# Constant matmuls on TensorE in the waits of three norms, in an eight-core hybrid diffusion backbone

## The chip, the cores and the metric

One Trainium2 chip, all eight cores. Every core runs the same program on its own eight columns of the latent grid; no core waits for another. The metric is device microseconds of the slowest core.

## The reference

Two layers over 512 latent tokens (8 rows by 64 columns) and 256 context tokens, width 1024, all in float32.

```python
for i in range(DEPTH):                      # DEPTH = 2
    h = modulate(rmsnorm(x, norm1_g[i]), sh1, sc1)
    # layer 0: short gated convolution, layer 1: neighbourhood attention,
    # latent queries read a window of latent keys and all context keys
    ...
    x = x + gt1 * y
    x = x + gt2 * squared_relu_mlp(modulate(rmsnorm(x, norm2_g[i]), sh2, sc2), mlp_w1[i], mlp_w2[i])
    # layer 0 does the same for the context tokens; layer 1 doesn't
return rmsnorm(x, final_g)
```

`rmsnorm` divides each token by the root of its mean square; `modulate` multiplies by a conditioned scale and adds a conditioned shift. Five norms follow one another: number 0 ahead of the convolution, 1 ahead of the first MLP, 2 ahead of the attention, 3 ahead of the second MLP, 4 the last one.

## The kernel before

**Tiles.** Channels lie on the 128 partitions, in KT = 8 tiles. A core keeps the latent columns that its queries can see, so layer 0 works on TOK = 440 tokens (184 latent, 256 context; 456 with the halo of the convolution), and the part of layer 1 behind the keys and values on its NQ = 64 queries. A weight of 128 x 1024 elements (512 KB) is a unit; `UNITS` of them are read in one fixed order.

**Split products.** In layer 0 and for the keys and values a product of two float32 matrices is made of three passes in the fp32r form: activations and weights are each split into a high part and a rest (`h_hi`, `h_lo`, `g_hi`, `g_lo`, `w_hi`, `w_lo`). `narrow_units` (L675, matmuls at L686) makes 24 matmuls of 128x440 for a unit: 8 k-tiles, three passes each. `v_unit` (L691, matmuls at L703) makes the values. From the queries on, the products are plain float32 with 512-column matmuls (`wide_unit`, L707, matmuls at L712), and each such matmul leaves two records in the trace; a sum of two stacked halves is turned back by `unstack` (L718).

**Order.** Every engine walks the same hand-written list `EVENTS` (`schedule()`), and waits on semaphores for what it needs. PSUM has 8 banks; `bank_plan()` gives each result a bank by the same list, and `claim(use)` (L590) waits until the result that last held the bank was read. Bank 6 holds the mean squares (`ms`), bank 7 the inverse roots spread over all partitions (`inv`); both are used by nothing else between the norms of layer 0.

**Norms 1 and 2** (all tokens). ScalarE squares the last k-tile of `x_kept` after VectorE has added the last unit's result to it (`residual`, L1186). On TensorE `mean_squares(n)` (L643) first sums what was already added up (`square_sums`, L649), then waits for the last squares (`sq_done`) and adds them (L653). ScalarE takes the root (L856), VectorE the reciprocal and puts it on diagonals (`inv_diagonals`, L1095). `inverse_rows(n)` (L657) waits for these (`diag_done`) and spreads them with matmuls against ones (L663). VectorE then makes `normed` (L1128), ScalarE `h_hi` (L866), VectorE `h_lo` (L1137), k-tile by k-tile. The next product follows on TensorE: after norm 1 a pair of MLP units whose matmuls are interleaved, so that each k-tile feeds six matmuls (`narrow_units` with two units, waiting on `hh_done` and `hl_done` for each k-tile); after norm 2 the values, 24 matmuls of 110x512 for a unit of two k-tiles.

**Norm 3** (64 queries). `unstack` sums the attention's output (L718), VectorE adds it to the queries' stream, ScalarE squares, VectorE adds the squares pairwise, and `norm_queries(n)` on TensorE (L667) waits for `sums_done` and sums over partitions (L672); root, reciprocal, scale and shift follow on ScalarE and VectorE, and then the units of the second MLP. Norm 4 has the same form and ends the kernel.

**Loads.** SyncE issues all weight loads in order (`load(u)`, L494). A unit goes to the place that comes free first; the places in the space of `h`, `w` (30 loads in layer 1) wait for the last unit of the keys (`units_done` at `U_OUT`), most others for the unit that held the place. The second MLP has 64 units.

Of the kernel before, what the change touches and what calls it, by code (L numbers as in the profile page):

```python
# [166 lines left out]
NCONST = P + NQ + LK  # L167
# [107 lines left out]
def build(nc, wts, adas, xh, xk, params, consts, rpb, out):  # L275
# [56 lines left out]
    def fixed(name, shape, dt=F32):  # L332
        nonlocal w
        t = at(name, shape, dt, w)
        w += (int(np.prod(shape[1:])) + 7) // 8 * 8
        return t

    CO = fixed("consts", [P, NCONST])
    PAR = fixed("params", [P, NPAR])
    ONES = fixed("ones", [P, P])  # L340
# [26 lines left out]
    with ExitStack() as es:  # L367
        PS = es.enter_context(nc.psum_tensor("ps", [P, 8, 512], F32))
# [38 lines left out]
        def bank(use):  # L407
            return PS[:, PLAN[use][0], :]

        def freed(use):  # L410

            _, engine, count, _ = PLAN[use]
            return FREE[engine], count
# [28 lines left out]
        def tokens(n):  # L442

            return (LH, TOKH, TWH) if n == 0 else (LK, TOK, TW)
# [144 lines left out]
        def _(pe):  # L589
            def claim(use):  # L590

                before = PLAN[use][3]
                if before is not None:
                    pe.wait_ge(*freed(before))
                return bank(use)

            def start():
# [15 lines left out]

                scale_tile(0)
                mean_squares(0)
                scale_tile(1)
                inverse_rows(0)
                dsts = [claim(("unit", u)) for u in range(FIRST)]

                def products(k, split, act_, us):  # L620
                    for u in us:
                        last = k == KT - 1 and split is WL
                        mm = pe.matmul(dsts[u][:, 0:TOKH], narrow(split, u)[:, k, :], act_[:, k, :],  # L623
                                       start=(k == 0 and split is WH and act_ is HH), stop=last)
                        if last:
                            mm.then_inc(units_done, 1)

                for what, k, *us in START_STEPS:
# [9 lines left out]
                    else:  # L638
                        for u in us:
                            wait_split(pe, u)  # L640
                        products(k, WL, HH, us)

            def mean_squares(n):  # L643

                _, tok, width = tokens(n)
                dst = claim(("ms", n))
                pe.wait_ge(ss_done, 6 * n + 6)
                for t in range(TT):
                    pe.matmul(dst[0:width, t:t + 1], SS[:, t * width:(t + 1) * width], ONES[:, 0:1],  # L649
                              start=(t == 0), stop=False, skip_group_check=True)  # L650
                pe.wait_ge(sq_done, KT * n + KT)
                for t in range(TT):
                    mm = pe.matmul(dst[0:width, t:t + 1], SQ[:, 1, t * width:(t + 1) * width], ONES[:, 0:1],  # L653
                                   start=False, stop=True, skip_group_check=True)
                mm.then_inc(ms_done, 1)

            def inverse_rows(n):  # L657

                width = tokens(n)[2]
                dst = claim(("inv", n))  # L660
                pe.wait_ge(diag_done, n + 1)
                for t in range(TT):
                    mm = pe.matmul(dst[:, t * width:(t + 1) * width], ONES[0:width, :], DI[0:width, t * width:(t + 1) * width],  # L663
                                   start=True, stop=True, skip_group_check=True)
                mm.then_inc(inv_done, 1)

            def norm_queries(n):  # L667

                dst = claim(("ms", n))
                pe.wait_ge(sums_done, 2 * (n - 3) + 2)  # L670
                for k in range(KT // 4):
                    mm = pe.matmul(dst[:, 0:NQ], ONES[:, :], SQQ[:, k, :], start=(k == 0), stop=(k == KT // 4 - 1))  # L672
                mm.then_inc(ms_done, 1)

            def narrow_units(us, hi, lo, tok, ready=None):  # L675

                dsts = [claim(("unit", u)) for u in us]
                for k in range(KT):
                    if k == 0:
                        for u in us:  # L680
                            wait_split(pe, u)
                    for pass_, (split, act_) in enumerate(((WH, hi), (WL, hi), (WH, lo))):
                        if ready and pass_ != 1:
                            pe.wait_ge(ready[pass_ // 2], ready[2] + k + 1)
                        for u, dst in zip(us, dsts):
                            mm = pe.matmul(dst[:, 0:tok], narrow(split, u)[:, k, :], act_[:, k, 0:tok],  # L686
                                           start=(k == 0 and pass_ == 0), stop=(k == KT - 1 and pass_ == 2))
                            if k == KT - 1 and pass_ == 2:
                                mm.then_inc(units_done, 1)
# [101 lines left out]
            for ev in EVENTS:  # L791
# [3 lines left out]
                elif what == "norm":  # L795
                    if ev[1] < 3:
                        mean_squares(ev[1])
                        inverse_rows(ev[1])
                    else:
                        norm_queries(ev[1])  # L800
# [715 lines left out]
```

## Time and profile before

| | us |
|---|---|
| median of 3 runs (lowest to highest) | 758.78 (756.26 to 759.31) |
| the profiled execution's own time | 759.39 |
| its slowest cores: 2, 6, 7 (span) | 757.6 |
| its other cores: 0, 1, 3, 4, 5 (span) | 757.0, 753.9, 753.7, 749.8, 751.8 |
| core 6: TensorE busy | 724.3 |
| core 6: VectorE, ScalarE, GpSimd busy | 464.1, 255.5, 133.1 |

The profile shows one execution. A span is the time from the first to the last instruction of a core. "PE" is TensorE's matmuls, "PEld" its weight loads, "DVE" VectorE, "ACT" ScalarE, "SPq" SyncE's queue of loads. [...] A matmul's duration in a record is longer than its distance to the next one, since matmuls are pipelined; rates are read from the starts. In a row of windows each engine has its busy time in the stretch and behind it, in brackets, the number of records.

### The profile page before, as it was taken

The page shows a single profiled execution, that of the slowest core. Times are in us where ns is not written, and L with a number is a line of the kernel's source. Part 1 is how long each engine was busy: PE and PEld are TensorE (multiplying, and loading weights), DVE is VectorE, ACT ScalarE, POOL GpSimd, SP SyncE. Part 2 cuts the span into 40 slices and gives each one's busy share as a digit, 9 for nine tenths or more (in the row PEclk, how much of TensorE's full clock was granted, in tenths as well). Part 3 has the DMA queues.
Part 4 walks back from the last instruction along what each step waited for, and adds up shares of the span by engine and source line. Part 5 has one row for each costly group of instructions (what it writes and reads, how often), then busy time and mean ns, then how long its engine had stood idle before and what let it go on. Part 6 is the DMA issues. An engine that isn't in the chain of part 4 may idle for free.

```text
span 757.6 us, 9316 instructions; the slowest of 8 cores (749.8 to 757.6 us)
## 1 busy us (share of the span) xinstructions
PE 724.3 (96%) x3448; PEld 618.1 (82%) x3448; DVE 464.1 (61%) x763; ACT 255.5 (34%) x398; POOL 133.1 (18%) x100
## 2 busy tenths in 40 slices
PE   5999999999998999999999999999899999969995
PEld 3988999999997999999999999999867598734332
DVE  4897888887857999656765676556481233330002
ACT  4423223223324642354235422543252233322111
POOL 0683223422100420021002100220020221000000
PEclk9558888888888999999999999999989999989998
DMA  8986676966740686545557898773219691399992
GB/s 259 329 268 178 189 204 186 256 204 193 228 140 6 199 244 223 195 157 183 187 191 209 242 277 247 216 227 117 84 60 316 205 301 63 77 322 337 315 337 98
DMA packets 42525, 156.59 MB, mean 207 GB/s; under 512 B 4720, under 2 KB 4976, under 8 KB 42352
## 3 DMA queue, kind: packets, MB, share of 16 engines
q1 hardware_dynamic: 42336, 155.24, 66.2%
q0 software_dynamic: 144, 0.75, 0.3%
q8 instruction: 28, 0.46, 0.3%
q14 instruction: 17, 0.14, 0.1%
HBM read 155.71 MB, written 0.26 MB: 206 GB/s over the span
## 4 chain that ended last, share of the span: by engine, by line
PE 90%; DMA 4%; DVE 2%; POOL 2%; ACT 1%; issue 1%; SPq 0%; DVEq 0%; ACTq 0%
PE ps L686 66%; PE ps L712 7%; PE ps L703 6%; PE ps L623 3%; DMA raw_w<-wts 2%; PE ps L610 2%; PE ps L718 2%; DMA ada_pe<-adas 2%; PE ps L786 1%; PE ps L770 1%; PE ps L663 1%; POOL w_lo L538 1%; POOL x_with_neighbours L544 1%; POOL h_lo L551 1%; PE ps L776 0%
## 5 line engine op out<-in xcount | busy, mean ns | idle before, releaser
L1057 DVE CUSTOM_DVE_ANT_0 ada_products<-ada_tiles,silu_rows 128x1024 f32<-128x1024 f32 x144 | 197.0, 1368 | 6.4 <-DMA ada_tiles<-adas 1.9
L686 PE MATMUL ps<-h_hi,w_hi 128*128 128x440 f32 (+1 forms) x480 | 181.2, 381 | 2.5 <-ACT h_hi L866 1.5
L686 PE MATMUL ps<-h_hi,w_lo 128*128 128x440 f32 (+1 forms) x480 | 180.0, 378 | 0.0
L686 PE MATMUL ps<-h_lo,w_hi 128*128 128x440 f32 (+1 forms) x480 | 179.9, 378 | 0.0
L1043 DVE TENSOR_TENSOR w_lo<-raw_own,w_hi 128x1024 fp32r<-128x1024 f32 (+3 forms) x105 | 129.3, 1232 | 81.7 <-ACT w_hi L843 80.7
L843 ACT ACTIVATE w_hi<-raw_own 128x1024 fp32r<-128x1024 f32 x105 | 110.2, 1051 | 138.3 <-PE ps L686 130.6
L686 PE MATMUL ps<-g_hi,w_hi 128*128 128x440 f32 x320 | 117.9, 368 | 0.0
L686 PE MATMUL ps<-g_hi,w_lo 128*128 128x440 f32 x320 | 117.9, 368 | 0.0
L686 PE MATMUL ps<-g_lo,w_hi 128*128 128x440 f32 x320 | 117.5, 367 | 0.0
L686 PEld LDWEIGHTS ps<-h_hi,w_hi 128*128 128x128 f32 x480 | 95.9, 200 | 10.7 <-issue 4.4
L686 PEld LDWEIGHTS ps<-h_hi,w_lo 128*128 128x128 f32 x480 | 95.9, 200 | 6.5 <-issue 0.2
L686 PEld LDWEIGHTS ps<-h_lo,w_hi 128*128 128x128 f32 x480 | 95.6, 199 | 6.2
L574 POOL TENSOR_TENSOR g_lo<-relu,g_hi 128x440 fp32r<-128x440 f32 x32 | 41.1, 1284 | 267.8 <-ACT relu L919 267.8
L686 PEld LDWEIGHTS ps<-g_hi,w_hi 128*128 128x128 f32 x320 | 61.8, 193 | 3.8
L686 PEld LDWEIGHTS ps<-g_lo,w_hi 128*128 128x128 f32 x320 | 61.7, 193 | 3.9
L686 PEld LDWEIGHTS ps<-g_hi,w_lo 128*128 128x128 f32 x320 | 61.7, 193 | 3.5
L1186 DVE SCALAR_TENSOR_TENSOR x_kept<-ps,ada,x_kept 128x184 f32<-128x184 f32 x80 | 32.1, 442 | 35.3 <-PE ps L686 34.0
L538 POOL TENSOR_TENSOR w_lo<-raw_own,w_hi 128x320 fp32r<-128x320 f32 (+2 forms) x25 | 36.8, 1482 | 30.5 <-ACT w_hi L843 30.5
L1365 DVE COPY sums<-ps 128x512 f32<-128x512 f32 x1 | 0.7, 692 | 66.0 <-PE ps L712 66.0
L916 ACT ACTIVATE relu<-ps 128x440 f32<-128x440 f32 x32 | 17.2, 538 | 70.1 <-PE ps L686 70.1
L610 PEld LDWEIGHTS ps<-silu_c,ada_pe 128*128 128x128 f32 x128 | 25.5, 300 | 3.4 <-DMA ada_pe<-adas 2.9
L610 PE MATMUL ps<-silu_c,ada_pe 128*128 128x2 f32 x128 | 24.7, 324 | 2.0 <-DMA ada_pe<-adas 2.0
(172 smaller groups left out, 672.2 us busy)
## 6 DMA issues: line engine op xcount, KB each, us to landing
raw_own<-wts SPq DMA_DIRECT2D x120, 512.0 KB, 4.6
ada_tiles<-adas SPq DMA_DIRECT2D x88, 512.0 KB, 5.0
raw_w<-wts SPq DMA_DIRECT2D x16, 512.0 KB, 18.6
raw_h<-wts SPq DMA_DIRECT2D x14, 512.0 KB, 15.7
raw_ada<-wts SPq DMA_DIRECT2D x12, 512.0 KB, 9.1
raw_g<-wts SPq DMA_DIRECT2D x9, 512.0 KB, 13.7
raw_x<-wts SPq DMA_DIRECT2D x9, 512.0 KB, 16.2
ada_pe<-adas SPq DMA_DIRECT2D x8, 512.0 KB, 18.4
```

What stands on the lines that cost most here:

```text
L538: pool.tensor_tensor(*lo_parts(u, 0, split_columns(u))).then_inc(lo_pool, 1)
L574: pool.tensor_tensor(GL[:, s, :], AA[:, s % 2, :], GH[:, s, :].bitcast(F32), ALU.subtract).then_inc(g_lo, 1)
L610: mm = pe.matmul(dst[:, 0:2], ADP[j][:, k, :], CSI[:, k, :], start=(k == 0), stop=(k == KT - 1), skip_group_check=True)
L623: mm = pe.matmul(dsts[u][:, 0:TOKH], narrow(split, u)[:, k, :], act_[:, k, :], start=(k == 0 and split is WH and act_ is HH), stop=last)
L686: mm = pe.matmul(dst[:, 0:tok], narrow(split, u)[:, k, :], act_[:, k, 0:tok], start=(k == 0 and pass_ == 0), stop=(k == KT - 1 and pass_ = ...
L703: mm = pe.matmul(bank(("v", half, t))[0:TW, :], h[:, k, t * TW:(t + 1) * TW], wide(split, u)[:, kk, :], start=(k == 0 and pass_ == 0), sto ...
L712: mm = pe.matmul(dst[kk * NQ:(kk + 1) * NQ, :], queries[:, k0 + kk, :], raw[:, kk, :], start=first, stop=last)
L843: act.activation(WH[:, u % SPLITS, :], RAWS[PLACE_OF[u][0]][:, :], ACT.Copy).then_inc(hi_done, 1)
L916: act.activation(RR[:, s % 2, :], bank(("unit", u))[:, 0:TOK], ACT.Relu).then_inc(act_free, 1)
L1043: dve.tensor_tensor(*lo_parts(u, split_columns(u), D)).then_inc(lo_done, 1)
L1057: dve.tensor_tensor_reduce(JUNK[:, :], AR[:, n % ADA_SLOTS, :], CB[:, cond, :], 1.0, 0.0, ALU.mult, ALU.add, ACC[:, cond, tile:tile + 1]). ...
L1186: ins = dve.scalar_tensor_tensor(X[:, k, a:b], y[:, a:b], ADA[:, 0, cond, gate + k:gate + k + 1], X[:, k, a:b], ALU.mult, ALU.add)
```

## The change

A new function `keep_busy(times, b)` issues that many float32 matmuls of a tile of ones (`ONES`, 128x128) with 376 columns of constants (`CO`: an identity, a stacked identity and the attention's mask) into PSUM bank `b`. Nobody reads what they leave there, and none of them has a semaphore. They are called in `mean_squares` and `inverse_rows` for norms 1 and 2 and in `norm_queries` for norm 3. In norms 1 and 2 one goes ahead of the wait for the last squares and two follow the mean squares, all into bank 7, whose claim for `inv` is also waited for there; two more follow the inverse rows, into bank 6. In norm 3 four stand ahead of the wait for the squares' sums and three behind the mean squares, into bank 7. Norms 0 and 4 are as before. In all, 17 matmuls are added.

```diff
--- before.py
+++ after.py
@@ -640,6 +640,11 @@
                             wait_split(pe, u)
                         products(k, WL, HH, us)
 
+            def keep_busy(times, b):
+
+                for _ in range(times):
+                    pe.matmul(PS[:, b, 0:NCONST], ONES[:, :], CO[:, :], start=True, stop=True, skip_group_check=True)
+
             def mean_squares(n):
 
                 _, tok, width = tokens(n)
@@ -648,11 +653,16 @@
                 for t in range(TT):
                     pe.matmul(dst[0:width, t:t + 1], SS[:, t * width:(t + 1) * width], ONES[:, 0:1],
                               start=(t == 0), stop=False, skip_group_check=True)
+                if n:
+                    claim(("inv", n))
+                    keep_busy(1, 7)
                 pe.wait_ge(sq_done, KT * n + KT)
                 for t in range(TT):
                     mm = pe.matmul(dst[0:width, t:t + 1], SQ[:, 1, t * width:(t + 1) * width], ONES[:, 0:1],
                                    start=False, stop=True, skip_group_check=True)
                 mm.then_inc(ms_done, 1)
+                if n:
+                    keep_busy(2, 7)
 
             def inverse_rows(n):
 
@@ -663,14 +673,20 @@
                     mm = pe.matmul(dst[:, t * width:(t + 1) * width], ONES[0:width, :], DI[0:width, t * width:(t + 1) * width],
                                    start=True, stop=True, skip_group_check=True)
                 mm.then_inc(inv_done, 1)
+                if n:
+                    keep_busy(2, 6)
 
             def norm_queries(n):
 
                 dst = claim(("ms", n))
+                if n == 3:
+                    keep_busy(4, 7)
                 pe.wait_ge(sums_done, 2 * (n - 3) + 2)
                 for k in range(KT // 4):
                     mm = pe.matmul(dst[:, 0:NQ], ONES[:, :], SQQ[:, k, :], start=(k == 0), stop=(k == KT // 4 - 1))
                 mm.then_inc(ms_done, 1)
+                if n == 3:
+                    keep_busy(3, 7)
 
             def narrow_units(us, hi, lo, tok, ready=None):
 
```

TensorE's order around norm 1 (norm 2 has the same rows), in the kernel before:

```order
L686 MATMUL ps<-g_lo,w_hi 128x440
L649 MATMUL ps<-ones,square_sums 110x1 x4
L653 MATMUL ps<-ones,squares 110x1 x4
L663 MATMUL ps<-inv_diagonals,ones 128x110 x4
L686 MATMUL ps<-h_hi,w_hi 128x440 x2
```

And with the change, where L654, L661, L673 and L702 are the old L649, L653, L663 and L686:

```order
L702 MATMUL ps<-g_lo,w_hi 128x440
L654 MATMUL ps<-ones,square_sums 110x1 x4
L646 MATMUL ps<-consts,ones 128x376
L661 MATMUL ps<-ones,squares 110x1 x4
L646 MATMUL ps<-consts,ones 128x376 x2
L673 MATMUL ps<-inv_diagonals,ones 128x110 x4
L646 MATMUL ps<-consts,ones 128x376 x2
L702 MATMUL ps<-h_hi,w_hi 128x440 x2
```

Nothing else changed its place: the constant matmuls stand between what were neighbours.

TensorE's order around norm 3, before:

```order
L712 MATMUL ps<-raw_ada_118,o_queries 64x512 x2
L718 MATMUL ps<-consts,sums 128x64 x8
L672 MATMUL ps<-squares_queries,ones 128x64 x2
L712 MATMUL ps<-raw_g_121,h_queries 64x512 x2
L712 MATMUL ps<-raw_ada_119,h_queries 64x512 x2
```

And with the change (L734, L686 and L728 are the old L718, L672 and L712):

```order
L728 MATMUL ps<-raw_ada_118,o_queries 64x512 x2
L734 MATMUL ps<-consts,sums 128x64 x8
L646 MATMUL ps<-consts,ones 128x376 x4
L686 MATMUL ps<-squares_queries,ones 128x64 x2
L646 MATMUL ps<-consts,ones 128x376 x3
L728 MATMUL ps<-raw_g_121,h_queries 64x512 x2
```

Here too the seven new matmuls are all that came in.

## Rows read from the trace of the kernel before

**Rows 1.** The page: granted TensorE clock in tenths, 40 slices of 18.9 us.

```profile
PEclk9558888888888999999999999999989999989998
```

**Rows 2.** Windows, core 6: length, busy us (x records) of each engine, PEclk, DMA share, GB/s.

```profile
226.87:233.40 6.53, 2.88 (x26) 2.60 (x24) 3.23 (x11) 1.88 (x5) 0.00 (x0) 0.90 0.11 42
232.16:238.98 6.82, 5.58 (x15) 5.11 (x16) 6.51 (x18) 4.34 (x10) 0.00 (x0) 0.50 0.01 2
543.04:550.48 7.44, 3.80 (x26) 3.41 (x24) 3.31 (x12) 1.88 (x5) 0.00 (x0) 0.71 0.09 37
546.18:556.42 10.24, 7.96 (x22) 6.13 (x23) 7.62 (x20) 4.34 (x10) 0.00 (x0) 0.50 0.00 0
556.42:597.80 41.38, 41.38 (x181) 30.63 (x180) 13.56 (x21) 10.25 (x15) 4.07 (x3) 1.00 0.71 229
675.88:682.72 6.84, 4.07 (x12) 2.07 (x14) 3.40 (x8) 0.31 (x1) 0.00 (x0) 0.50 0.99 340
```

**Rows 3.** Timeline, core 6, TensorE, norm 1: start us, us, what [idle before <-releaser].

```profile
226.87 0.84 PE L649 MATMUL ps<-ones,square_sums 128*110 128x1 f32 x8
228.52 0.93 PE L653 MATMUL ps<-ones,squares 128*110 128x1 f32 x8 [0.82 <-ACT squares L852]
230.76 1.11 PE L663 MATMUL ps<-inv_diagonals,ones 110*128 110x110 f32 x8 [1.31 <-DVE inv_diagonals L1095]
233.40 1.07 PE L686 MATMUL ps<-h_hi,w_hi 128*128 128x440 f32 x2 [1.52 <-ACT h_hi L866]
...
235.00 0.94 PE L686 MATMUL ps<-h_lo,w_hi 128*128 128x440 f32 x2
235.74 0.93 PE L686 MATMUL ps<-h_hi,w_hi 128*128 128x440 f32 x2
...
245.23 0.56 PE L686 MATMUL ps<-h_lo,w_hi 128*128 128x440 f32 x2
```

**Rows 4.** Timeline, core 6, VectorE, the same norm.

```profile
235.86 0.80 DVE L1128 SCALAR_TENSOR_TENSOR normed<-x_kept,scale_terms,ps 128x184 f32<-128x184 f32 x2
...
237.47 0.80 DVE L1128 SCALAR_TENSOR_TENSOR normed<-x_kept,scale_terms,ps 128x184 f32<-128x184 f32 x2
...
243.04 1.52 DVE L1137 SCALAR_TENSOR_TENSOR h_lo<-normed,ada,h_hi 128x184 fp32r<-128x184 f32 x4
```

**Rows 5.** Timeline, core 6, TensorE, norm 2.

```profile
546.94 2.02 PE L663 MATMUL ps<-inv_diagonals,ones 110*128 110x110 f32 x8 [1.31 <-DVE inv_diagonals L1095]
550.48 2.02 PE L703 MATMUL ps<-w_hi,h_hi 128*110 128x512 f32 x4 [1.52 <-ACT h_hi L866]
```

**Rows 6.** Timeline, core 6, TensorE, norm 3.

```profile
671.68 1.97 PE L718 MATMUL ps<-consts,sums 128*128 128x64 f32 x16 [1.28 <-ACT sums L975]
676.70 1.09 PE L672 MATMUL ps<-squares_queries,ones 128*128 128x64 f32 x4 [3.04 <-DVE squares_queries L1271]
679.74 1.98 PE L712 MATMUL ps<-raw_g,h_queries 128*64 128x512 f32 x4 [1.96 <-issue]
```

**Rows 7.** Windows, core 6, ahead of and during the last weights' stream.

```profile
625.00:655.00 30.00, 30.00 (x167) 27.07 (x166) 9.87 (x27) 9.17 (x19) 3.31 (x2) 1.00 0.12 40
657.00:744.00 87.00, 80.17 (x405) 34.60 (x403) 9.34 (x31) 17.91 (x38) 0.00 (x0) 0.96 0.98 319
```

**Rows 8.** Chain that ended last, core 6, in order of time: start us, us, what.

```profile
726.62 18.59 DMA raw_w<-wts
...
745.35 1.09 PE ps L712 x4
```

**Rows 9.** Windows, core 6: dense TensorE work at two granted clocks.

```profile
72.00:218.00 146.00, 145.72 (x629) 136.88 (x628) 125.04 (x195) 42.23 (x56) 40.38 (x30) 0.81 0.69 201
245.00:543.00 298.00, 298.00 (x1492) 280.01 (x1492) 208.76 (x302) 116.73 (x166) 41.09 (x32) 1.00 0.66 202
```

**Rows 10.** Windows, core 7: the first two norms.

```profile
226.00:245.00 19.00, 15.06 (x71) 12.87 (x70) 13.26 (x37) 8.26 (x19) 0.00 (x0) 0.82 0.09 29
543.00:562.00 19.00, 15.36 (x69) 12.12 (x68) 13.48 (x39) 8.41 (x19) 0.00 (x0) 0.82 0.07 25
```

## The prediction

> **What bounds the kernel now.** I read the profile in this order. First the granted clock over the span. It is at nine tenths or full from the middle on, with dips of one tenth in the slices that hold the norms [rows 1]. What lies in the dips has to be asked of windows. Then the windows around the three norms, on core 6, one of the three slowest. [...] Ahead of each fall TensorE was mostly waiting or doing small matmuls: of the 6.53 us from the first mean-square matmul of norm 1 to the next product it is busy 2.88. Third, the timeline of a norm. It shows three waits, 0.82, 1.31 and 1.52 us, each ended by ScalarE or VectorE, with short groups of matmuls between them [rows 3]. The same waits stand in norm 2 [rows 5], and norm 3 has 1.28, 3.04 and 1.96 [rows 6]. Those waits belong to a chain over three engines and the change doesn't touch it. What it can touch is the clock behind them. The work from norm 1 to norm 2 and on to the last key unit is bound by TensorE: in the 298 us between the two norms it is busy for all 298 [rows 9]. Last, the loads: the DMA share is 0.12 ahead of the last key unit and 0.98 in the 87 us behind it [rows 7], so the second MLP has two masters, TensorE and the stream of weights, close together. On core 6 the stream wins at the very end: the last link is a load of 18.59 us, landed at 745.21, and the last weight's matmuls start at 745.35 [rows 8].
>
> **What the change adds.** 17 float32 matmuls of 376 columns, two records each by the pattern of the other float32 matmuls. No row shows this shape. The nearest at full clock is the dense stretch with 1492 records of (nearly all) 440 columns in 298 us, 0.200 us each [rows 9]. That bounds a constant matmul by 0.40 us from above, and by columns it would be 0.34, which I take. At half clock two records of 440 columns take 0.74 us, from 235.00 to 235.74 [rows 3], so one constant matmul takes 0.63 by columns, at most 0.74.
>
> Do they delay anything? In norms 1 and 2 one stands in 0.82 us of waiting, two in 1.31, two in 1.52: at full clock 0.34, 0.68, 0.68, all covered. At half clock 0.63, 1.26, 1.26, still covered, with 0.05 us left in the second place; by the upper bound, 1.48, it would be 0.17 late there. In norm 3 four stand in 3.04 and three in 1.96: 1.36 and 1.02 at full clock, 2.52 and 1.89 at half. So the matmuls cost nothing at full clock, and between 0 and 0.6 us in all (0.17 twice, and 2.22 in 1.96 once) if the clock falls as before. The two claims are free, since the banks' readers finished a norm earlier or stand ahead in the same chain. Nothing is queued behind a new wait: the added ones were waited for a few instructions later anyway.
>
> **What they may give: the clock stays at 1.00 through the norm.** The trace of before can't show whether they are enough. The waits that stay empty shrink from 3.65 us of a norm to about 1.95 in norms 1 and 2, none over 0.9. Against that stand rows where the clock stood through thinner work: on core 6 it is still 1.00 behind the 1.28 us wait and the small matmuls of L718, and falls only at 675.9, two microseconds into the next wait [rows 2, 6]. I take it that it holds in norms 1 and 2, and mostly in norm 3, where one wait of 1.28 us gets nothing and 1.7 us of another stay empty.
>
> *Norm 1, 0.6 us.* At half clock are 5.6 us of the pair's matmuls, worth 2.8. But not all of that comes back. The pair needs six matmuls for a k-tile, 1.20 us at full clock, while VectorE delivers a k-tile every 1.61 us (235.86 to 237.47) and has the last `h_lo` ready at 243.04 + 1.52 = 244.56 [rows 4]. The last two matmuls that need it start at 245.23 [rows 3]. They can't start before some 244.6, so the gain is 0.6, and VectorE is what is late next.
>
> *Norm 2, 3.9 us.* The inverse rows take 2.02 us here and 1.11 in norm 1 at full clock: 0.9 [rows 3, 5]. The values start at 550.48 and run at half clock until 556.42: 5.94 us, half of it is 2.97 [rows 2, 5]. Here nothing takes the gain back: a k-tile feeds twelve matmuls, at 41.38 / 181 = 0.229 us each 2.7 us, well over VectorE's 1.61.
>
> *Norm 3, 0 us on core 6, up to 2.0.* The mean squares would take half of 1.09, and 2.98 us of the MLP's matmuls lie at half clock [rows 2, 6]: 0.5 + 1.5 = 2.0. But the last load lands 0.14 us before its matmuls start [rows 8], and the DMA share of 0.98 says that an earlier request would not land earlier. So I take 0. What is late next is the load. The gains of norms 1 and 2 aren't lost like this: 30 of the loads wait for the last key unit, which comes earlier by the whole gain, and the queues are nearly idle just ahead of it.
>
> Sum for core 6: 759.4 - 0.6 - 3.9 - 0 = 754.9. Core 7, as slow, has the lower clock in norm 1 for as long (0.82 over 19 us) and in norm 2 for less (0.82 against about 0.73 by the stretches of core 6) [rows 10]; it should gain about as much, more in norm 1 where its inverse rows are slow too. The profiled execution is 0.6 us over the median of 758.8, so the forecast for the median is **754.3**.
>
> [...] Our rows have the clock fall behind waits of at most 1.52 us separated by small matmuls. [...]
>
> **The rivals.**
> *A: the loads don't cap norm 3.* Then 2.0 more come off: 752.9. For it: on core 6 the load is late by only 0.14 us, so other cores may have slack. Against it: the metric is the slowest core.
> *B: the matmuls are too few somewhere.* If the clock still falls in norm 1 the result is 755.5, if in norm 2 758.8; with eight cores, the slowest one may be either. Middle 757.2. For it: half of each wait stays empty.
> *C: the change doesn't do what it says, and the clock falls everywhere as before:* 759.4 to 760.0 by the costs above. For it: the fall comes behind groups of small matmuls too, so being busy alone isn't enough.
> *D: the stream of the last weights ends at the same time whatever TensorE does:* 759.4. Against it: the idle queues ahead of the last key unit.
> *E, slower: a third granted clock, 0.81.* Core 6 ran at 0.81 from 72 to 218 us, with 146.00 / 629 = 0.232 us for a record against 0.200 at 1.00 [rows 9]. If more activity without pause brings this back behind a norm, each microsecond so spent loses 0.14, so it decides from 4.5 / 0.14 = 32 us on. For as long as the row's 146 us it costs 20: 775. Against it: 298 us of dense work on the same core at 1.00. [...]
>
> **How the numbers follow.** Chances: forecast 0.62, A 0.10, B 0.13, C 0.08, D 0.03, E 0.04. In terms of the median, 0.6 lower than the sums: 754.3, 752.3, 756.6, 758.8 to 759.4, 758.8, 774. The runs of before spread by 3 us, which moves a median by about 1. The range 751.5 to 757.8 holds the forecast, A and most of B with that spread, and leaves out C, D, E and a part of B, under 2 in 10. A measurement of this kernel can tell about 0.5%, 3.8 us, from no change, so faster means below 755.0. The forecast lies 0.7 below that and A 2.7: 0.49 + 0.09, and 0.03 from B, gives 0.61. Slower is E, 0.04. The rest, 0.35, is within.
>
> **What would show it.** Right: PEclk 1.00 over 226 to 245 and 543 to 562 on all cores; the records of the constant matmuls inside the old waits, with the waits behind them ending at the same distance; inverse rows of norm 2 at 1.1 us; the values ending about 50.9 us behind norm 2's first matmul instead of 54.8 (543.04 to 597.80); only 0.6 us off the pair behind norm 1; the second MLP's last matmuls waiting for `raw_w`, longer than before. Wrong: half clock behind norm 1 or 2 on a slow core (B, C), a last load that lands no earlier (D), a stretch at 0.81 behind a norm (E), or a real matmul that starts right behind a constant one where its operands were long there.

## The result, and the profile after

| | us |
|---|---|
| median before, 20 runs | 759.04 |
| median with the change, 20 runs | 755.58 |
| ratio, 95% interval | 0.9947 (0.9928 to 0.9966) |
| the profiled execution, its slowest core (6) | 751.34, span 749.6 |

The change makes the kernel faster by 0.53%, 4.0 us of 759.04, and by the interval by 2.6 to 5.5. The ratio compares executions in which no die ran slow, while the medians take all 20 and are 3.5 us apart. The forecast was a gain of 4.5 us. The two profiled executions differ by more, 759.39 to 751.34, and most of the excess isn't the change's: core 6 reaches norm 1 at 222.40 instead of 226.87 us, because in the execution of before it worked at 0.81 of the clock from 72 to 218 us [rows 9]; at 77 us the two executions still stood within 0.2 us of each other. So I compare stretches, not spans.

The page's line of the granted clock now has no dip at the norms [rows 1]:

```profile
PEclk9559999999999999999999999999999999999998
```

The stretches that answer to [rows 2], core 6 (length, busy us and records of each engine, PEclk as the granted share of TensorE's full clock, DMA share, GB/s):

```profile
222.40:228.93 6.53, 6.21 (x35) 4.03 (x34) 3.23 (x11) 1.87 (x5) 0.00 (x0) 1.00 0.08 34
538.56:545.10 6.54, 6.22 (x35) 4.03 (x34) 3.31 (x12) 1.88 (x5) 0.00 (x0) 1.00 0.07 29
545.10:589.69 44.59, 44.59 (x192) 33.08 (x192) 19.41 (x36) 13.44 (x23) 4.06 (x3) 1.00 0.64 211
671.14:737.00 65.86, 64.04 (x316) 25.24 (x316) 0.66 (x2) 11.18 (x24) 0.00 (x0) 1.00 0.97 325
```

The stretch from the first mean-square matmul to the next product lasts 6.53 us in norm 1, as before, with TensorE busy for 6.21 instead of 2.88; in norm 2 it lasts 6.54 instead of 7.44. All of it is at 1.00. The timeline of norm 1 (TensorE, core 6; columns as in [rows 3]):

```profile
222.40 0.84 PE L654 MATMUL ps<-ones,square_sums 128*110 128x1 f32 x8
223.10 0.88 PE L646 MATMUL ps<-consts,ones 128*128 128x376 f32 x2
224.06 0.93 PE L661 MATMUL ps<-ones,squares 128*110 128x1 f32 x8
224.85 1.51 PE L646 MATMUL ps<-consts,ones 128*128 128x376 f32 x4
226.30 1.11 PE L673 MATMUL ps<-inv_diagonals,ones 110*128 110x110 f32 x8
227.25 1.44 PE L646 MATMUL ps<-consts,ones 128*128 128x376 f32 x4
228.93 0.64 PE L702 MATMUL ps<-h_hi,w_hi 128*128 128x440 f32 x2 [0.24 <-ACT h_hi L882]
...
239.44 0.68 PE L702 MATMUL ps<-h_lo,w_hi 128*128 128x440 f32 x2 [0.15 <-DVE h_lo L1153]
...
240.75 0.56 PE L702 MATMUL ps<-h_lo,w_hi 128*128 128x440 f32 x2
```

The groups that do real work start at the same distances as in [rows 3]: 1.66, 3.90 and 6.53 us behind the first. So the constant matmuls delayed nothing here. But they are longer than I had priced them: four records last 1.51 us and two 0.88, which is 0.315 us a record and 0.63 a matmul. The three waits of this norm are nearly full, not half empty. VectorE's last `h_lo` rows answer to [rows 4]:

```profile
238.59 1.51 DVE L1153 SCALAR_TENSOR_TENSOR h_lo<-normed,ada,h_hi 128x184 fp32r<-128x184 f32 x4
```

Norm 2 (see [rows 5]) has its inverse rows at full clock, 1.11 us instead of 2.02:

```profile
542.47 1.11 PE L673 MATMUL ps<-inv_diagonals,ones 110*128 110x110 f32 x8
...
545.10 1.15 PE L719 MATMUL ps<-w_hi,h_hi 128*110 128x512 f32 x4 [0.24 <-ACT h_hi L882]
```

Norm 3 on core 6 (see [rows 6]), and the end of its chain of waits (see [rows 8]):

```profile
663.60 1.97 PE L734 MATMUL ps<-consts,sums 128*128 128x64 f32 x16 [1.27 <-ACT sums L991]
665.41 2.75 PE L646 MATMUL ps<-consts,ones 128*128 128x376 f32 x8
668.52 0.66 PE L686 MATMUL ps<-squares_queries,ones 128*128 128x64 f32 x4 [0.37 <-DVE squares_queries L1287]
669.02 2.11 PE L646 MATMUL ps<-consts,ones 128*128 128x376 f32 x6
671.14 1.08 PE L728 MATMUL ps<-raw_g,h_queries 128*64 128x512 f32 x4
```

```profile
718.94 18.26 DMA raw_w<-wts
737.20 0.14 issue
737.33 1.09 PE ps L728 x4
```

The second MLP starts 7.54 us behind the sum's first matmul instead of 8.06, and none of that reaches the end: the last link is again a load.

**Where the time came from**, all eight cores, from starts in the timelines. A: from norm 1's first mean-square matmul to the first matmul of the third MLP unit. B: from norm 2's to the first query matmul. C: from the first matmul of the attention output's sum to the last weight's last record.

| core | A before | A after | B before | B after | C before | C after |
|---|---|---|---|---|---|---|
| 0 | 18.75 | 18.75 | 54.59 | 51.12 | 73.45 | 73.77 |
| 1 | 19.65 | 18.75 | 53.51 | 51.12 | 74.73 | 72.00 |
| 2 | 18.79 | 18.75 | 54.77 | 51.13 | 75.16 | 72.64 |
| 3 | 19.64 | 18.75 | 54.68 | 51.12 | 74.49 | 74.10 |
| 4 | 19.91 | 18.74 | 53.32 | 51.12 | 74.40 | 73.17 |
| 5 | 19.33 | 18.73 | 53.51 | 51.13 | 75.06 | 72.05 |
| 6 | 18.76 | 18.75 | 54.73 | 51.13 | 74.15 | 74.22 |
| 7 | 19.64 | 18.74 | 53.52 | 51.13 | 74.65 | 71.59 |

What lies between A and B, and between B and C, is the same to 0.1 us. On core 6 the change gives 0.0, 3.6 and -0.1; the rest of its 8.0 us are the 4.5 ahead of norm 1. B gave 2.2 to 3.6 everywhere. A gave up to 1.2, and only to the cores on which the clock had fallen early enough to slow the inverse rows too. C gave from -0.3 to 3.1, and the least, -0.3 to 1.2, to just those cores that end last: 0, 3, 4 and 6. In the execution of before C holds 9.0 us at 0.81 on core 2 and 5.3 on core 3, so a part of what these two show isn't the change's. Of the 24 norms that got constant matmuls (three on each of eight cores) one still has half clock, norm 3 of core 2 (PEclk 0.50 from 663.07 to 666.48 us). From the end of C to the end of the kernel it is 11.74 to 11.79 us on seven cores, but 13.26 on core 0: TensorE waits 0.89 us for its last load, the clock falls to 0.50 already 0.2 us behind the start of the sum instead of 2.2 to 4.3 us, and the sum takes 3.49 us instead of 1.97.

### The profile page after: what moved, and what is told of

Same layout as the page of the kernel before. It is cut to its first block, busy times and chain, and to the rows that moved or that the text cites. A ratio compares the mean times of both kernels' runs of the same rounds, so it can differ in the third digit from the quotient of the medians.

```text
span 749.6 us, 9383 instructions; the slowest of 8 cores (744.2 to 749.6 us)
## 1 busy us (share of the span) xinstructions
PE 714.6 (95%) x3482; PEld 597.4 (80%) x3482; DVE 465.0 (62%) x763; ACT 255.8 (34%) x398; POOL 134.8 (18%) x100
## 4 chain that ended last, share of the span: by engine, by line
PE 74%; DVE 14%; issue 4%; DMA 4%; POOL 2%; ACT 2%; SPq 0%; DVEq 0%; ACTq 0%; POOLq 0%
PE ps L702 50%; DVE ada_products L1073 8%; PE ps L728 8%; PE ps L719 6%; PE ps L623 3%; DMA raw_w<-wts 2%; PE ps L610 2%; PE ps L734 2%; DMA ada_pe<-adas 2%; DVE conv_y L1184 1%; POOL x_with_neighbours L544 1%; DVE normed L1144 1%; PE ps L802 1%; ACT w_hi L859 1%; PE ps L786 1%
## 5 line engine op out<-in xcount | busy, mean ns | idle before, releaser
L702 PE MATMUL ps<-h_hi,w_hi 128*128 128x440 f32 (+1 forms) x480 | 174.7, 367 | 10.3 <-POOL w_lo L538 9.1
L1059 DVE TENSOR_TENSOR w_lo<-raw_own,w_hi 128x1024 fp32r<-128x1024 f32 (+3 forms) x105 | 131.7, 1255 | 77.5 <-ACT w_hi L859 76.5
L702 PE MATMUL ps<-h_lo,w_hi 128*128 128x440 f32 (+1 forms) x480 | 174.1, 365 | 0.9 <-DVE h_lo L1153 0.3
L702 PE MATMUL ps<-h_hi,w_lo 128*128 128x440 f32 (+1 forms) x480 | 173.6, 364 | 0.0
L702 PE MATMUL ps<-g_hi,w_hi 128*128 128x440 f32 x320 | 116.2, 363 | 0.7 <-ACT g_hi L923 0.7
L702 PE MATMUL ps<-g_lo,w_hi 128*128 128x440 f32 x320 | 115.8, 362 | 0.5 <-POOL g_lo L569 0.5
L702 PE MATMUL ps<-g_hi,w_lo 128*128 128x440 f32 x320 | 116.1, 363 | 0.0
L702 PEld LDWEIGHTS ps<-h_hi,w_hi 128*128 128x128 f32 x480 | 90.2, 188 | 21.1 <-issue 14.3
L702 PEld LDWEIGHTS ps<-h_lo,w_hi 128*128 128x128 f32 x480 | 89.6, 188 | 9.6 <-DVE h_lo L1153 3.1
L702 PEld LDWEIGHTS ps<-h_hi,w_lo 128*128 128x128 f32 x480 | 90.1, 188 | 6.7 <-issue 0.2
L702 PEld LDWEIGHTS ps<-g_hi,w_hi 128*128 128x128 f32 x320 | 60.2, 188 | 5.1 <-ACT g_hi L923 1.1
L702 PEld LDWEIGHTS ps<-g_lo,w_hi 128*128 128x128 f32 x320 | 60.0, 188 | 5.1 <-POOL g_lo L569 0.9
L702 PEld LDWEIGHTS ps<-g_hi,w_lo 128*128 128x128 f32 x320 | 60.0, 188 | 3.7
```

Source lines behind the costliest of these rows:

```text
L1059: dve.tensor_tensor(*lo_parts(u, split_columns(u), D)).then_inc(lo_done, 1)
```

## The experiments

I kept two theories. **Theory 1:** the gain is the clock over work that TensorE bounds, so nearly all of it is B; A is paced by VectorE, C by the stream of weights. **Theory 2:** the full clock is worth something in all three places, and the shares differ only by chance. In some of these runs cores worked at 0.81 in other places, in kernels with and without constant matmuls; the stretches below are from cores that show 1.00 or 0.50 alone in them, unless the text says otherwise.

### One norm at a time

```diff
-                if n:
+                if n == 2:      # e1; n == 1 in e2; never in e3
...
-                if n == 3:
+                if False:       # e1, e2; as in the change in e3
```

> The constant matmuls of norm 2 alone. Theory 1 (the gain is the full clock over the values): from norm 2's first mean-square matmul to the first query matmul 51.1 us on every core, as with the whole change, against 53.3 to 54.8 before; norms 1 and 3 stay at half clock as before; the time is 3 to 4 us under before, as much as the whole change. Theory 2 (the gain is spread over the three norms): at most half of the change's gain, some 2 us.

> The constant matmuls of norm 1 alone. Theory 1 (VectorE paces the pair of units behind norm 1, so the clock there is worth nothing once the inverse rows are at full clock): from norm 1's first mean-square matmul to the first matmul of the third unit 18.75 us on every core, which is what cores 0, 2 and 6 of before already had, and up to 1.2 us less on the others; norm 2 as before, 53.3 to 54.8. Rival (the 0.6 us of the prediction): 18.2 us.

> The constant matmuls of norm 3 alone. Theory 1 (the stream of weights caps the second MLP on the later core of each neighbouring pair): from the first matmul of the attention output's sum to the last weight's matmul 71.5 to 73 us on cores that reach this point first, but 73.5 to 74.5, as before, on those that come later, so the slowest core gains under 1 us. Rival (TensorE bounds it): 71.5 to 72.5 on all cores and 2 to 3 us off the time.

Core 0 of the run with norm 2's alone, stretches A and B:

```profile
220.55:240.38 19.83, 16.16 (x73) 14.52 (x72) 14.73 (x39) 8.83 (x19) 0.00 (x0) 0.74 0.04 14
537.80:588.92 51.12, 50.80 (x227) 37.10 (x226) 22.75 (x46) 15.31 (x27) 4.08 (x3) 1.00 0.57 189
```

And of the run with norm 1's alone:

```profile
219.78:238.53 18.75, 17.54 (x84) 12.58 (x82) 14.73 (x39) 8.84 (x20) 0.00 (x0) 1.00 0.06 24
535.94:590.38 54.44, 50.79 (x218) 38.18 (x216) 22.65 (x46) 15.41 (x27) 4.08 (x3) 0.91 0.54 181
```

In these runs each norm's matmuls acted on the stretch behind it and on no other. Norm 2's alone bring B to 51.1 us on the six cores without 0.81 there (56.3 on the two with it). Norm 1's alone bring A to 18.73 to 18.75 on all eight: at an average clock of 1.00 it lasts as long as on core 6 of before, whose pair spent 5.6 us at half clock. The 18.2 of the prediction is not there. The time of the first of these couldn't be settled (1.0021, interval 0.9974 to 1.0068), so that norm 2's matmuls alone give as much as the change is shown by the stretches and not by a time. The other runs, up to the repeat, have one to three executions each and are read by their stretches too.

Norm 3's alone took me by surprise. C is 71.58 or 71.59 us on all six cores that don't show 0.81 in it, the late ones too. Here are cores 6 and 7, that reached C 8.5 us apart:

```profile
664.44:736.03 71.59, 71.21 (x354) 30.34 (x354) 5.11 (x16) 13.67 (x29) 0.00 (x0) 1.00 0.94 311
```

```profile
672.94:744.52 71.58, 71.20 (x353) 30.33 (x354) 5.10 (x16) 13.70 (x29) 0.00 (x0) 1.00 0.95 328
```

With the change, cores 6 and 7 were 2.6 us apart, and the later one took 74.22. So it looks as if a late core is held back only if its neighbour is close; in this run the three pairs were 5.6, 6.5 and 8.5 us apart. Norm 3's matmuls are worth 1.9 to 3.5 us there (73.45 to 75.11 without them, in the kernel before and in the run with norm 1's alone, where no 0.81 is in C). The DMA share of 0.94 and 0.95 in these rows stands beside a C that TensorE bounds, so a share near 1 doesn't by itself show that loads are late.

Theory 2 fails on A, which gave nothing to cores like core 6. Theory 1 fails on C in this last run: by the stretches its rival, that TensorE bounds C, came true.

### The stream of weights

```diff
-                sp.dma_start(RAWS[place][:, :], wts[u]).then_inc(w_in[place], 16)
+                cols = 512 if u >= U_MLP1 else D
+                sp.dma_start(RAWS[place][:, 0:cols], wts[u][:, 0:cols]).then_inc(w_in[place], 16)
...
-                    ... queries[:, k0 + kk, :], raw[:, kk, :], ...
+                    ... queries[:, k0 + kk, :], raw[:, kk if u < U_MLP1 else 0, :], ...
```

> The changed kernel with the loads of the second MLP halved (512 of 1024 columns of each weight unit; the matmuls of the second row tile read the first one's weights again, so the output isn't the reference's). Theory 1 (the memory stream caps the second MLP when two neighbouring cores stream at the same time): from the first matmul of the attention output's sum to the last weight's matmul 71.6 us on every core at full clock, the lowest value seen, where the change's profile has up to 74.2. Rival (the extra 2 us there are TensorE's own): 73 to 74 us on the same cores 0, 3, 4, 6.

> The same halved loads, constant matmuls in norms 1 and 2 alone. The same stretch 73.4 to 75.1 us, by how long the clock stays at half; the difference to the run with all of them, 1.9 to 3.5 us, is what norm 3's matmuls are worth where no load is late.

With all constant matmuls C is 71.58 to 71.59 on all six cores without 0.81, though these came in pairs 0.3 to 2.0 us apart. Core 4, the later of its pair:

```profile
668.07:739.66 71.59, 71.21 (x353) 30.32 (x354) 5.11 (x16) 13.69 (x29) 0.00 (x0) 1.00 0.46 140
```

The DMA share is 0.46, where it was 0.98 on this core with the change. Without norm 3's matmuls the six cores take 73.8 to 75.0. So TensorE's own time for C is 71.6 with them and 2.2 to 3.4 more without, and what the change's profile shows above 71.6 on cores 0, 3, 4 and 6 is waiting for loads. The loads of all eight cores were halved here. That it is the neighbour's stream that counts, and not that of all cores together, is argued from the pattern over the pairs and not shown by a run of its own.

### Once more, and six matmuls more

```diff
 def norm_queries(n):
-                if n == 3:
+                if n >= 3:
                     keep_busy(4, 7)
...
                     dst = claim((what,))          # the two sums
+                    keep_busy(1, 6)
```

> The changed kernel once more. Stretches as in its profile: 18.75 us behind norm 1 and 51.1 behind norm 2 on every core; the stretch from the attention output's sum to the last weight's matmul 71.6 us where neighbouring cores arrive several microseconds apart and 73 to 74.2 on the later core where they arrive within 3 us. Time 3 to 5 us under before. Rival for the last number (a fixed limit of the memory): over 73 on the later core of each pair however far apart.

> The change and six constant matmuls more: one in the wait ahead of each of the two sums (attention output and second MLP), four in the wait for the squares' sums of norm 4. The 1.28 us wait at norm 3 is no longer empty, so no core falls to half clock there (one core of the change's profile did, and lost 1.2 us); and norm 4's mean squares take 0.66 instead of 1.10 us: last weight's matmul to the end 11.3 us instead of 11.75. Rival (nothing left to win at the end): 11.75. Time 0 to 1 us under the change.

Both ran on one chip, on which the kernel before took 772.99. The change: 767.88, ratio 0.9939 (0.9918 to 0.9960). With six more: 765.97, ratio 0.9915 (0.9897 to 0.9933). The medians are 1.9 us apart, where 0 to 1 was expected, but the intervals of the two overlap, so the step between them rests on the profile. In the repeat A is 18.73 to 18.76 and B 51.12 to 51.14 on all cores. C is 71.59, 71.72, 71.59 and 71.58 on the earlier core of each pair, and 72.69, 72.90, 73.28 and 72.74 on the later. Three of these are under the 73 that was expected, and the core with 73.28 came 3.5 us behind its neighbour, outside the 3 us that were named. The rival, a limit that holds however far apart, isn't tested here, as no pair was farther apart; the run with norm 3's alone speaks against it. Two cores of a pair, the earlier first:

```profile
677.16:748.74 71.58, 71.20 (x353) 30.34 (x354) 5.11 (x16) 13.67 (x29) 0.00 (x0) 1.00 0.96 325
```

```profile
678.13:750.87 72.74, 71.82 (x354) 30.18 (x354) 5.10 (x16) 13.69 (x29) 0.00 (x0) 1.00 0.97 327
```

Being late isn't enough: core 6 reaches C at 677.16, behind cores 1 and 3 (674.04 and 675.64), and takes 71.58 where they take 72.69 and 72.90. These times are counted from each core's own start. In this run every stretch at 0.81 begins and ends on both cores of a pair within 0.2 us, so the two starts lie about that close; for cores of different pairs nothing shows it.

With six more, the stretch from the last weight's last record to the end is 11.21 to 11.26 us on all eight cores, against 11.74 to 11.77 in the repeat, so filling norm 4's wait is worth 0.5 us. The clock holds through norm 3 on all eight, but it did in the repeat too, so that the matmul in the 1.28 us wait helps is not shown. In the change's own profile the clock fell on core 2:

```profile
660.97 1.97 PE L734 MATMUL ps<-consts,sums 128*128 128x64 f32 x16 [1.28 <-ACT sums L991]
662.78 4.44 PE L646 MATMUL ps<-consts,ones 128*128 128x376 f32 x8
667.05 0.55 PE L686 MATMUL ps<-squares_queries,ones 128*128 128x64 f32 x4
```

Ahead of the fall is the 1.28 us wait with nothing in it and the small matmuls of the sum. Then the four constant matmuls take 4.44 us instead of 2.75, in a wait of 3.04, and the mean squares start 6.08 us behind the sum instead of 4.92. In the kernel before it was 5.02 us [rows 6], so here the constant matmuls cost 1.1. In the five runs with these seven matmuls in norm 3 (the change, the repeat, norm 3's alone, the halved loads and the last run below) the clock fell there on 3 of 40 cores, each time within 2.2 us of the start of the sum, right behind the empty wait. The version with six more is the one to keep of those that I ran.

### Fewer, shorter, more

```diff
-                for _ in range(times):
+                for _ in range((times + 1) // 2):     # e4; 2 * times in e12
```

> One constant matmul in each of the three places of norms 1 and 2, two and two in norm 3. Theory 1 (clock all or nothing by how much of the waits is filled): if one is enough, the same 18.75 and 51.1 us as the change on all cores; if not, half clock comes back on some or all cores and the second number is 53 to 55 there. Rival (the number doesn't matter, any matmul in each wait holds the clock): 51.1 on all eight.

One in each wait holds the clock in norm 1 on all eight cores, and in norm 2 on five. On cores 1, 4 and 5 it falls behind norm 2, and B is 52.67, 53.54 and 53.38 us. Both the theory's "not enough" and its "enough" hold on some core. With two and two in norm 3 it falls there on cores 1, 4, 5 and 7. Core 4, norm 2:

```profile
538.32 0.93 PE L661 MATMUL ps<-ones,squares 128*110 128x1 f32 x8
539.12 0.88 PE L646 MATMUL ps<-consts,ones 128*128 128x376 f32 x2
540.56 1.99 PE L673 MATMUL ps<-inv_diagonals,ones 110*128 110x110 f32 x8 [0.57 <-DVE inv_diagonals L1111]
```

```diff
-                for _ in range(times):
-                    pe.matmul(PS[:, b, 0:NCONST], ONES[:, :], CO[:, :], ...)
+                for _ in range(5 * times // 2):       # e11
+                    pe.matmul(PS[:, b, 0:16], ONES[:, :], CO[:, 0:16], ...)
```

> Five matmuls of 16 columns for every two constant matmuls of 376: TensorE is busy in the waits about as long, by the records, but streams few columns. Theory 1 (what holds the clock is columns streamed, not records): half clock behind all three norms as before, 18.75 to 19.9 and 53.3 to 54.8 us. Rival (being busy is enough): 18.75 and 51.1 us on every core.

The clock falls behind all three norms on all eight cores, to 0.50 for 6.8 us or more each time. TensorE's records fill the waits here, and it doesn't help. Core 2, norm 2:

```profile
549.79 0.60 PE L646 MATMUL ps<-consts,ones 128*128 128x16 f32 x4
...
551.54 1.27 PE L646 MATMUL ps<-consts,ones 128*128 128x16 f32 x10
552.98 1.57 PE L673 MATMUL ps<-inv_diagonals,ones 110*128 110x110 f32 x8 [0.18 <-DVE inv_diagonals L1111]
554.35 2.18 PE L646 MATMUL ps<-consts,ones 128*128 128x16 f32 x10
```

It is worse than nothing: the last ten records, now at half clock, take 2.18 us in a wait of 1.52. A is up to 20.58 us, where it was at most 19.91 before, and C 75.0 to 76.7, where it was 73.5 to 75.1. B is up to 56.8, but it holds 6.7 us or more at 0.81 on every core of this run and can't be compared.

> Every constant matmul twice. By the change's trace one takes 0.65 us at full clock: two, four and four in waits of 0.82, 1.31 and 1.52 us are 0.5, 1.3 and 1.1 us too long, so 2.9 us more in norms 1 and 2 each (norm 2's stretch 54.0 us), and eight and six in norm 3's waits of 3.04 and 1.5 are 2.2 and 2.4 too long. Rival (the prediction's 0.34 us each): 0, 0.1 and 0 too long, 51.2 us, and nothing in norm 3.

At 1.00 throughout, A is 20.1 and B 53.3 us on all cores, 1.4 and 2.2 over the change. That is less than the expected 2.9, by half in A, and far from the 0.1 that the prediction's price gives. C is 75.29 us on cores 4 to 7, 3.7 over, and 76.97 to 76.99 on cores 0 to 3, where the clock falls to 0.50 for 3.4 us in norm 3 although twice as many stand there. Core 4, norm 2, where eight records take 2.77 us in a wait of 1.31:

```profile
554.54 2.77 PE L646 MATMUL ps<-consts,ones 128*128 128x376 f32 x8
```

So the change fills its waits nearly to the brim and not past it, and twice as many lose 2.2 of the 2.2 to 3.6 us that B gave.

### Who paces the pair behind norm 1

```diff
                 for k in range(KT):
...
+                    if n == 1:
+                        dve.engine_nop().then_inc(hl_done, 1)
+                        continue
```

> The kernel before without VectorE's h_lo in norm 1 (h_lo keeps its old values, so the first MLP's output is wrong): VectorE then delivers a k-tile about every 0.9 us and can't pace the pair. Without constant matmuls the pair runs at half clock: 18.7 to 19.9 us from norm 1's first mean-square matmul to the third unit, about as before.

> The changed kernel without VectorE's h_lo in norm 1 (h_lo keeps its old values). Theory 1 (VectorE's pace took norm 1's gain): now 6.5 us and 48 matmuls at 0.2, 16.2 us, 2.5 less than the run without constant matmuls. Rival (something else, as the weights' w_lo, holds the third unit back): 18.7 us again.

Without `h_lo`, stretch A on a core at half clock (before) and on one at full clock (with the change):

```profile
221.24:239.83 18.59, 14.94 (x73) 13.70 (x72) 11.64 (x27) 8.83 (x19) 0.00 (x0) 0.82 0.14 46
```

```profile
219.22:235.43 16.21, 15.89 (x83) 13.12 (x82) 10.58 (x26) 8.83 (x19) 0.00 (x0) 1.00 0.06 17
```

With VectorE out of the way the full clock is worth 2.4 us in A; with it, 0.0 on such a core. The rival, `w_lo`, would have held the third unit back here too.

## Why the prediction came out as it did

**The clock holds through the norms:** right, in 23 of 24 places. On core 6 of before it was 0.50 in each of the three, for 6.82, 10.24 and 6.84 us [rows 2]. In the change's profile PEclk is 1.00 on all eight cores from 226 to 245 us and from 543 to 562. Behind norm 3 it is 1.00 on seven, and 0.50 from 663.07 to 666.48 us on core 2. That one fall is where two of the waits were named as open. In the repeat PEclk is 1.00 on all eight from 221 to 245, from 548 to 562 and from 673 to 690 us.

**The price of a constant matmul:** wrong by a factor of nearly two, 0.34 us against 0.63. The nearest row that I took [rows 9] is of fp32r matmuls, 0.200 us for a record of 440 columns. A record of the float32 ones of 128 output rows took 0.315 us for 376 columns, both at 1.00, so a price by columns did not carry over from the one to the other. The upper bound of 0.40 was below the truth. It cost nothing, since 0.63, 1.26 and 1.26 still fit in 0.82, 1.31 and 1.52. What I called the price at half clock, 0.63, is the one at full. So "still covered" at half clock was wrong too, as core 2 shows. That waits stay half empty was wrong as well, and with it the support for rival B.

**Norm 1, 0.6 us:** the place and the cause were right, VectorE's pace, the size was not: 0.0 on core 6. I took the last `h_lo`, ready at 244.56, as the limit. It is the one before. VectorE makes the last two k-tiles one after the other, so behind the seventh's `h_lo` (ready near 239.39 in the profile after) TensorE still has two matmuls of that tile and six of the last. 239.44 plus eight matmuls, about 0.21 each, is 241.15, where the third unit starts. In the kernel before, the seventh's `h_lo` is ready near 243.84, and TensorE takes it 0.2 us later, without a wait of its own:

```profile
244.03 0.56 PE L686 MATMUL ps<-h_lo,w_hi 128*128 128x440 f32 x2
```

Eight matmuls of 0.20 from there are 245.63, 18.76 us behind the norm's start. So TensorE, with 1.20 us of work for a k-tile that comes every 1.61, had made good all that the half clock had cost by the time of the last two k-tiles.

**Norm 2, 3.9 us:** 3.6. The 0.9 of the inverse rows came. The values gave 2.7 instead of 2.97: a record takes 0.43 us at half clock (14 from 550.48 to 556.50) but 0.232 at full (192 in 44.59), so the full clock is worth 0.46 of the time at half clock and not 0.50.

**Norm 3, 0 on core 6:** right in number, C went from 74.15 to 74.22, and in part by luck. On core 7, just as slow before, C went from 74.65 to 71.59. The reason was right in kind, the stream. The argument from the DMA share was not: 0.94 to 0.96 stands also where C is 71.6. What I didn't see is that the limit isn't the core's alone: by the pattern over the pairs it binds the later of two neighbouring cores, and only if they come close together. The gain to be had without it is 1.9 to 3.5 us.

**The sum:** 4.5 us forecast and 4.0 measured, with 3.6 explained on core 6 and the rest within the interval. The interval of 2.6 to 5.5 can't tell 4.5 from 3.6, so that the sum fits says nothing for the 0.6 of norm 1. The time of 754.3 was 1.3 under the measured 755.58, which also lies above the 755.0 that the prediction had set as its bound for "faster", an outcome that it gave a chance of 0.61. Rival A, the loads don't cap norm 3, is what some cores did and not the ones that end last. Rivals B and C did not come. D did not: core 6's last load landed at 737.20 instead of 745.21, 8.0 earlier, 3.5 of them behind norm 1. E, a stretch at 0.81 because of the matmuls, is not in the change's profile; in other runs 0.81 appears in kernels with and without constant matmuls (with them, on core 6 of the repeat from 246.3 to 275.3 us; without, on core 6 of before from 60.7 to 220.2). But in 13 of the change's 20 executions some pair of cores has a mean clock under 0.94, where the profiled one has 0.97 on all, and these 13 are the longest, from 754.64 us on. For the 20 executions of before these clocks aren't known, so whether the change brings more of this stays open.

**The waits ahead of the fall:** the prediction speaks of waits of at most 1.52 us; that holds for norms 1 and 2, and norm 3 has one of 3.04 [rows 6]. On all eight cores of before the clock was at 0.50 in or behind each of the three norms, for 6.8 or 10.2 us each time, and the work that it met was slower: on core 6 the inverse rows of norm 2 took 2.02 us instead of the 1.11 at 1.00. From what length of wait on the clock falls is not shown by any run here.

## What to carry to other kernels

Ask for each stretch behind a wait what bounds it at full clock before counting half clock as lost time: here the same trick gave 3.6 us where TensorE was the bound, nothing where VectorE delivered the operands, and on the cores that end last at most 1.2 where loads did. Filling matmuls must be of a size that a run has shown to hold the clock (376 columns did, 16 did not) and must end before the real operand is there; price them by a row of the same type and output shape, since half as many let the clock fall on some cores and twice as many cost 2.2 us. Where the clock still fell with the others filled, it was right behind the wait left empty; that filling it too helps is likely, not shown.

## What the runs showed of the hardware that I had not expected

- A float32 matmul of 128 output rows and 376 columns took 0.63 us at 1.00, 0.315 a record, while the fp32r ones of 440 columns start 0.20 apart.
- Matmuls of 16 columns that fill the waits by their records (ten in 1.27 us) did not hold the clock in any of 24 norms; ones of 376 columns held it in 23, and in 24 when run again.
- In the second MLP at full clock, later cores of a neighbouring pair took 72.1 to 74.2 us when they came 0.3 to 3.5 us behind the earlier one, 72.0 and 72.1 at 3.8 and 4.8 us, and 71.6 when they came 5.6 to 8.5 us behind. With half the bytes cores 0.3 to 2.0 us apart took 71.6 too.
- The clock of 0.81 came and went in pairs of neighbouring cores: in the repeat all its stretches begin and end on both cores of a pair within 0.2 us.
